# Second expert product on the two row halves of the array, in a two-layer decoder trunk on one core

**Trace summary.** How to read it: one execution, slowest core, us unless ns; L and a number is a source line. 1 busy time by engine, 2 the same in 40 slices (tenths; PEclk the granted TensorE clock), 3 DMA queues, 4 the chain that set the end, 5 groups by cost and what they waited for, 6 DMA issues and landing times.

```text
span 2425.6 us, 43553 instructions
## 1 busy us (share of the span) xinstructions
PE 2404.8 (99%) x17531; PEld 2231.4 (92%) x17531; DVE 1756.2 (72%) x2966; ACT 1399.6 (58%) x2071; POOL 791.8 (33%) x452
## 2 busy tenths in 40 slices
PE   9999999999999999999999999999999999999999
PEld 8999999999999988888898999999999999888887
DVE  7988787498489965555678886865974899655555
ACT  5586664444677754445555965644446777544444
POOL 0011410288898820000000113003888998100000
PEclk9999999999999999999999999999999999999999
DMA  6633345355544455566555333453555444555555
GB/s 255 220 122 123 107 144 193 137 186 183 176 163 159 157 187 195 191 215 234 180 191 208 120 126 109 154 186 135 184 183 174 161 162 157 191 191 192 196 194 173
DMA packets 96678, 419.24 MB, mean 173 GB/s; under 512 B 10848, under 2 KB 11360, under 8 KB 79584
## 3 DMA queue, kind: packets, MB, share of 16 engines
q1 hardware_dynamic: 96480, 416.47, 50.5%
HBM read 415.38 MB, written 1.05 MB: 172 GB/s over the span
## 4 chain that ended last, share of the span: by engine, by line
PE 90%; DVE 4%; ACT 2%; DMA 2%; issue 1%; POOL 1%; SPq 0%; DVEq 0%; ACTq 0%
PE banks L2179 28%; PE banks L389 18%; PE banks L391 18%; PE banks L390 18%; PE banks L2161 3%; DMA xr<-in_xstream 1%; PE banks L832 1%; DVE ring_lo L364 1%; PE banks L793 1%; PE banks L809 1%; DMA ring<-in_wstream 1%; POOL xr_lo L1838 1%; PE banks L849 1%; PE banks L2020 0%; PE banks L732 0%
## 5 line engine op out<-in xcount | busy, mean ns | idle before, releaser
L1833 ACT ACTIVATE xr_hi<-xr 128x1024 fp32r<-128x1024 f32 x512 | 541.2, 1058 | 537.1 <-DMA xr<-in_xstream 537.0
L1838 POOL TENSOR_TENSOR xr_lo<-xr,xr_hi 128x1024 fp32r<-128x1024 f32 x256 | 620.1, 2426 | 389.1 <-ACT xr_hi L1833 388.3
L389 PE MATMUL banks<-featH,xr_hi 128*128 128x256 f32 x2048 | 576.7, 282 | 1.8 <-POOL xr_lo L1838 1.8
L390 PE MATMUL banks<-featL,xr_hi 128*128 128x256 f32 x2048 | 575.7, 281 | 0.0
L391 PE MATMUL banks<-featH,xr_lo 128*128 128x256 f32 x2048 | 575.5, 281 | 0.0
L1838 DVE TENSOR_TENSOR xr_lo<-xr,xr_hi 128x1024 fp32r<-128x1024 f32 x256 | 313.8, 1226 | 297.9 <-ACT xr_hi L1833 297.7
L389 PEld LDWEIGHTS banks<-featH,xr_hi 128*128 128x128 f32 x2048 | 386.1, 189 | 2.6 <-POOL xr_lo L1838 1.8
L390 PEld LDWEIGHTS banks<-featL,xr_hi 128*128 128x128 f32 x2048 | 386.4, 189 | 0.0
L391 PEld LDWEIGHTS banks<-featH,xr_lo 128*128 128x128 f32 x2048 | 386.4, 189 | 0.0
L389 PE MATMUL banks<-featH,ring_hi 128*128 128x256 f32 x1232 | 351.8, 286 | 1.2 <-DVE ring_lo L364 0.8
L390 PE MATMUL banks<-featL,ring_hi 128*128 128x256 f32 x1232 | 346.3, 281 | 0.0
(11 more groups left out here) (372 smaller groups left out, 4141.9 us busy)
## 6 DMA issues: line engine op xcount, KB each, us to landing
xr<-in_xstream SPq DMA_DIRECT2D x512, 512.0 KB, 3.3
ring<-in_wstream SPq DMA_DIRECT2D x128, 1024.0 KB, 4.8
smw<-in_small SPq DMA_DIRECT2D x4, 617.0 KB, 10.1
first<-in_wstream SPq DMA_DIRECT2D x4, 512.0 KB, 5.6
first<-in_wstream SPq DMA_DIRECT2D x2, 1024.0 KB, 8.0
subk<-in_subkeys SPq DMA_DIRECT2D x2, 1024.0 KB, 6.9
x<-in_x SPq DMA_DIRECT2D x2, 512.0 KB, 5.5
big<-in_mix_row SPq DMA_DIRECT2D x4, 256.0 KB, 5.5
```

What stands on the lines that cost most here:

```text
L389: PE.matmul(o, s_hi_lo[0], m_hi_lo[0], start=first, stop=False)
L390: PE.matmul(o, s_hi_lo[0], m_hi_lo[1], start=False, stop=False)
L1833: A.activation(xr_hi[:, m % XR], xr[:, m % XR], ACT.Copy).then_inc(s_xhi, 1)
L1838: (PO if m < NKEY else V).tensor_tensor(xr_lo[:, m % XR], xr[:, m % XR], xr_hi[:, m % XR].bitcast(F32), ALU.subtract).then_inc(s_xlo_pool ...
```

**Timings so far.**

- median of 3 runs: 2428.51 us (2428.18 to 2429.76)
- span of the profiled execution: 2425.6 us, 2.9 us under the median
- PE busy: 2404.8 us, 99%, 17531 matmuls
- PEld busy: 2231.4 us, 92%
- DVE / ACT / POOL busy: 1756.2 (72%) / 1399.6 (58%) / 791.8 (33%) us
- loads: 419.24 MB, mean 173 GB/s

**Computes.**

```
for l in range(DEPTH):                       # DEPTH = 2
    x = x + hybrid_mixer(rms_norm(x, mix_norm_g[l]), ...)
    x = x + peer_ffn(rms_norm(x, ffn_norm_g[l]), peer_w_q[l], peer_sub_keys[l], peer_u[l], peer_v[l])

def peer_ffn(h, w_q, sub_keys, u, v):        # 128*128 experts, 8 heads, 16 of them each
    ... two top-16 searches give eidx and the gates g ...
    act = gelu(einsum('bchkd,bcd->bchk', u[eidx], h))
    return einsum('bchk,bchkd->bcd', g * act, v[eidx])
```

**Change tried.** From unit 4 on (`TILED`), each matmul of the second product is made as two: one over the array's rows 0 to 63, one over rows 64 to 127, that is over the first and the second 64 experts of the unit. The upper half adds into banks 0 to 3 as before, the lower one into banks 4 to 7. The two of a pair follow each other. Units 0 to 3 stay whole. At unit 4 PE waits in addition until all late pairs of the first product are gated, since these read banks 5 to 7. `add_sums` adds two banks where it added one, and the second add waits for the first.

```diff
+                TILED = 4
+                WHOLE, ROW_TILES = (slice(0, P),), (slice(0, P // 2), slice(P // 2, P))
...
                         pe.wait_ge(s_xlo_dve, past(s_xlo_dve) + i + 1)
+                        if i == TILED and t == 0:
+                            pe.wait_ge(s_gated, past(s_gated) + LATE_PAIRS)
...
                             for h in halves:
-                                mm = PE.matmul(bank[2 * t + h][:], p, w[:, m % XR, h * 512:(h + 1) * 512],
-                                               start=first_one and i == 0, stop=last and i == NKEY - 1)
+                                for n, rows in enumerate(WHOLE if i < TILED else ROW_TILES):
+                                    mm = PE.matmul(bank[4 * n + 2 * t + h][:], p[rows], w[rows, m % XR, h * 512:(h + 1) * 512],
+                                                   start=first_one and i == n * TILED, stop=last and i == NKEY - 1)
...
-                        V.tensor_tensor(xv, xv, bank[2 * t + h][:], ALU.add).then_inc(s_xffn, 1)
+                        dch.link(V.tensor_tensor(xv, xv, bank[2 * t + h][:], ALU.add))
+                        V.tensor_tensor(xv, xv, bank[4 + 2 * t + h][:], ALU.add).then_inc(s_xffn, 1)
```

**After the run.** Run time stayed within half a per cent, up by 0.25%.

The changed kernel has a median of 2434.7 us (2433.61 to 2436.76, 6 runs) where the kernel before has 2427.64 (2425.52 to 2429.76, 6 runs, three of them those shown above). The medians lie 7.1 us apart. The ratio is estimated at 1.0025, interval 1.0015 to 1.0035, which is 6.1 us, between 3.6 and 8.5. The forecast was 2432.3, +3.8, with a range of 2396 to 2442. A second series gave 2435.31 against 2430.14, ratio 1.0024 (1.0015 to 1.0033). The profiled execution has a span of 2431.8 us, 6.2 more than before.

A forecast was written before the change was run, and what follows sets the result against it. PE was taken as the bound, busy 99% of the span, with 28% of the chain on the second product. Terms of 0 + 0.2 + 0 + 2.9 + 0.7 = +3.8 us gave 2432.3 us, range 2396 to 2442.

The forecast's parts named there:

- The likeliest case: Second product: a pair of halves keeps the same distance as one whole matmul, 2432.3 us (2420 to 2442), chance 0.55.
- the sum: Whole kernel: 0 + 0.2 + 0 + 2.9 + 0.7 = +3.8 us, span 2429.4, median 2432.3.
- the turn: Unit 4 of each layer: going from whole matmuls to halves costs 0.1 us, 0.2 us in both layers.
- the clock: Second layer's start: granted clock may fall to half for 3.4 us, losing up to 1.7 us; two chances in five.
- Pair against whole: Second product: 2976 pairs of halves cost what 2976 whole matmuls cost, 0 us, bounds -12 and +9.
- the same q: Spacing of whole f32 matmuls of 256 columns, 0.213 to 0.216 us, used to bound a pair's cost from f32 rows.
- The adds where the second layer begins: Doubled, linked adds ahead of the squares and of `featL` delay the first projection matmul by 2.9 us (2.4 to 3.1).
- The last add: Kernel's end: two adds where one stood ahead of the store, +0.73 us.
- The new wait: Unit 4: PE's wait until the late pairs are gated is met 9 us ahead, 0 us.
- That the 13 ns go away: Second product: halves shed the 13 ns each matmul takes beyond its columns' 213 ns; -33 us, about 2400, chance 0.25.
- That the second half is not free: Second product: pairs spaced at 0.236 us or more instead of 0.226; 2462 to 2471 us, chance 0.16.
- Not side by side at fp32r: Second product: fp32r halves run one after the other, 673 us on top, 3105 us, chance 0.04.

The follow-up runs named there:

- blocks of 24: The changed kernel with 24 upper halves written first, then 24 lower ones (two units at a time): 2907.28 us.
- blocks of 12: The changed kernel with twelve upper halves written first, then twelve lower ones (a whole unit's): 2722.25 us.
- six to a block: The changed kernel with six upper halves, then six lower ones, written for each unit and token half: 2439.62 us.

**Why the prediction was right.**

The likeliest case came, with its mechanism, and one risk that stood beside the sum came too. The terms' sizes were less good than the total: the turn and the clock were set too low.

*Pair against whole, 0 us within -12 and +9.* Right: 528 pairs in a row took as long as 528 whole matmuls, and the kernel with the pairs and without the adds is at 1.0001 (0.9992 to 1.0010). The f32 rows were a good guide to fp32r. They were read with too little force: with the same q in both equations the pair lies within -3 and +1 ns of the whole, -8 and +4 us in all.

*The adds where the second layer begins, +2.9.* From the first add, which PE releases at the same point of its stream in both kernels, to L389's first start it was 1218.73 - 1212.44 = 6.29 us; after, 1223.58 - 1214.40 = 9.18. That is +2.9, by linked adds of 0.72 against the 0.73 taken. In the experiments with the adds under cover, or left out, the wait for `featL` is 1.14 again.

*The last add, +0.7.* Right: 0.72, and 0.78 with the wait for the last matmul.

*The turn, 0.1 us in each layer.* Too small. In the second layer PE goes from whole matmuls to halves without a wait:

```profile
2088.61 0.61 PE L2185 MATMUL banks<-xr_hi,acts_lo 128*128 128x512 f32 x2
2089.16 0.73 PE L2185 MATMUL banks<-xr_hi,p_hi 64*128 64x512 f32 x4
2089.73 0.63 PE L2185 MATMUL banks<-xr_lo,p_hi 64*128 64x512 f32 x4
2090.20 0.62 PE L2185 MATMUL banks<-xr_hi,acts_lo 64*128 64x512 f32 x4
```

Three groups take 1.59 us where before they take 1.36 (2083.95 to 2085.31), 0.23 more, and 0.25 once the distance is 0.227 again. The kernel with whole matmuls in two groups of banks has none of it at this place. So the turn comes to 0.5 us in both layers, where the sum had 0.2.

*The new wait, 0.* The profile names no wait for `s_gated`, and the last late pair was gated 9.9 us ahead (868.81 against 878.72). At unit 4 of the first layer PE waited 0.35 us for the rest of the activations, in a stretch where loads came late. Such waits differ from one profile to the next, also without halves.

*The clock, left out with two chances in five.* This term was mis-sized: at nothing in the sum, and "up to 1.7" in the text. The fall was seen behind this wait in each of the six profiles that have doubled adds and no filling (blocks of 24 had one more, ahead of it), and in none of the four that have single adds there, nor in the one with the wait filled (the kernel with the upper half alone had its clock low already and is not counted). In the changed kernel's two profiles it cost 2.1 and 1.5 us; it can last 6.8 us and not only 3.4.

*The sum.* The terms that the change made are 0.5 for the turns, 2.9 for the adds, 2.1 for the clock and 0.8 at the end, 6.3 us, and the spans differ by 6.2. That agreement is luck, as the same places in both profiles show:

| place | before | after | later by |
|---|---|---|---|
| second product of layer 1 begins | 866.82 | 867.30 | 0.48 |
| its unit 5 | 880.44 | 881.58 | 1.14 |
| first add | 1212.44 | 1214.40 | 1.96 |
| L389's first start | 1218.73 | 1223.58 | 4.85 |
| transposes behind it | 1221.65 | 1228.57 | 6.92 |
| second product of layer 2 begins | 2073.51 | 2078.18 | 4.67 |
| PE's last start | 2421.97 | 2427.35 | 5.38 |
| last add's end | 2423.08 | 2429.24 | 6.16 |

```profile
2073.51 0.63 PE L2179 MATMUL banks<-xr_hi,p_hi 128*128 128x512 f32 x2
```

```profile
2078.18 0.62 PE L2185 MATMUL banks<-xr_hi,p_hi 128*128 128x512 f32 x2
```

The changed kernel was already 0.48 us late before its first changed instruction, and 1.96 late before the first add, of which the turn is 0.25. Then it won 2.25 us back between 1228.57 and 2078.18, in code that both kernels share. The profile with the adds left out has both too (first add at 1214.44, 2.0 us late, then 1.8 won back), and that kernel's time is the one of the kernel before; with the adds under cover 0.1 us is lost there. With one profile of the kernel before, such differences of one or two us can't be told from scatter. Here they cancel to 0.1. In the changed kernel's second profile they do not: its span is 2433.5, 7.9 more than before, with the adds the same and a cheaper fall. So the terms are known from their own rows, and the total only as well as its interval, 3.6 to 8.5 us.

The forecast's absolute time leaned on one more accident. The text ahead of it calls the 2.9 us between span and median what a run adds; in the listed runs a time lies 1.8 us above its span, and the other 1.1 were scatter.

*The rivals.* That the 13 ns go away fell with the first pairs in the trace; nothing in them belongs to the array's whole height, since one half alone has the same distance. That the second half is not free fell with the 528 pairs, and with the adds left out. Not side by side at fp32r fell with the timeline. The Trainium skill (TensorE: Matmul & The Clock Gate, Measured speedup vs the span model) has about 4 ns for each further tile of a pack. In this stream of pairs it is not paid: the 528 pairs leave room for 0.04 ns each. The Trainium skill (same page, The mechanism) says that loads overlap running matmuls only when the row groups differ. That does not hold here, as the text before the run had argued from the busy times, loads 92% and matmuls 99% of the span: whole-array loads lay beside matmuls already, and nothing was won by having differing row groups.

**What to carry to other kernels.**

Splitting a full-height matmul into row halves bought nothing in a stage where PE is never kept waiting: both halves take as long as the whole, and what each matmul pays beyond its columns each half pays too. What it costs is elsewhere, in the second set of banks to be added. That costs nothing measurable as long as the adds lie beside matmuls, and about 1.4 us for each token half where PE waits for them. When an edit lengthens PE's waits at a stage's turn, here from 1.1 to 3.8 us, count a fall of the clock behind them as part of the price (1.5 to 2.1 us here), or fill the wait. And when a change of 0.2% is to be explained from two profiles, compare the same instruction's start in both, place by place: spans that agree with a sum can do so by scatter.

**What the runs showed of the hardware.**

- Matmuls on different row halves do not keep the order in which they are written: a half overtakes halves of the other rows, by three to four matmuls with their loads (617 and 515 halves in flight in 100 us with blocks of 12 and 24, 884 in the changed kernel). Starts in the order written would have cost 450 us with six to a block; it cost 4 to 5, in one run.
- A pair of row halves, 512 fp32r columns each, costs what one whole matmul costs, 0.227 us, to within 0.04 ns over 528 pairs. Going over from whole matmuls to halves costs 0.25 us once.
- In the run with only 64 rows at work the granted clock fell to 0.50 2 us behind a wait of PE of 0.60 us and stayed there for 150 us with PE busy, and the kernel took 69 us more than the kernel before. The same work in its second layer ran at 1.00, and so did all of the changed kernel's second product. What held the clock down is open.
- A stationary operand of 64 instead of 128 columns made the distance of 512-column fp32r matmuls longer, 0.230 against 0.227 us, in one run. Why is open.
